# One attention pattern's float32 outputs kept in another order in SBUF: copies write rows, additions read at a step

**Trace summary.** The page is one execution under the profiler, slowest core; times in us unless marked ns, Lnnn a source line. Parts: engine busy times, 40 slices in busy tenths (PEclk is TensorE's granted clock), DMA queues, the critical chain, the costliest instruction groups (busy, mean ns, idle before and its releaser), DMA issues.

```text
span 2036.7 us, 30267 instructions; the slowest of 8 cores (2010.0 to 2036.7 us)
## 1 busy us (share of the span) xinstructions
PE 1677.2 (82%) x9428; PEld 820.5 (40%) x9568; DVE 1278.4 (63%) x2027; ACT 859.6 (42%) x1139; POOL 603.3 (30%) x672
## 2 busy tenths in 40 slices
PE   3788889576868772599988988998899999999995
PEld 1344444244545451144433433444444444434442
DVE  0344444355656561379489488588597697696882
ACT  0344444376767672155145135235234234333340
POOL 1000010110000000426345445445444543543534
PEclk9899999867777686699999999989999999999998
DMA  9378666343131106644053143143143232331321
GB/s 143 53 100 111 94 88 82 83 125 73 34 69 32 32 14 169 139 145 145 31 177 125 48 160 125 52 156 124 63 158 112 88 141 104 124 125 63 127 81 42
DMA packets 121932, 201.31 MB, mean 99 GB/s; under 512 B 54576, under 2 KB 96688, under 8 KB 110384
## 3 DMA queue, kind: packets, MB, share of 16 engines
q1 hardware_dynamic: 57760, 153.22, 22.0%
q0 software_dynamic: 26448, 33.56, 12.5%
q10 hardware_dynamic: 37568, 12.59, 2.9%
HBM read 203.54 MB, written 40.89 MB: 120 GB/s over the span
## 4 chain that ended last, share of the span: by engine, by line
PE 46%; DVE 22%; issue 17%; ACT 6%; DMA 3%; ACTq 2%; POOL 2%; DVEq 1%; another core or an unknown queue 1%; SPq 0%; POOLq 0%
PE pall L576 15%; PE pall L562 12%; PE pall L451 7%; PE pall L502 5%; ACT sb_pt L624 3%; DVE sb_ys L835 3%; DVE sb_ys L825 3%; DVE sb_ys L822 3%; PE pall L472 3%; PE pall L542 2%; DVE sb_ys L832 2%; PE pall L446 2%; DVE sb_oT L780 2%; DVE sb_xr L797 2%; ACTq L599 2%
## 5 line engine op out<-in xcount | busy, mean ns | idle before, releaser
L562 PE MATMUL pall<-sb_hT,sb_wu 128*128 128x512 bf16 x2746 | 641.7, 388 | 59.4 <-DVE sb_ys L835 53.2
L699 ACT ACTIVATE sb_ys<-pall,sb_cst 128x512 f32<-128x512 f32 x352 | 254.3, 773 | 478.8 <-PE pall L562 441.4
L562 PEld LDWEIGHTS pall<-sb_hT,sb_wu 128*128 128x128 bf16 x2816 | 277.5, 100 | 404.9 <-issue 97.5
L576 PE MATMUL pall<-sb_wd,sb_gT 128*128 128x512 bf16 x1383 | 303.9, 379 | 1.3
L624 ACT ACTIVATE sb_pt<-pall 128x1024 bf16<-128x1024 f32 (+1 forms) x236 | 236.0, 1014 | 138.8 <-PE pall L472 101.4
L915 POOL TENSOR_TENSOR sb_gT<-sb_ys 128x512 bf16<-128x512 f32 x176 | 192.3, 1093 | 226.1 <-ACT sb_ys L671 138.2
L502 PE MATMUL pall<-sb_pt,sb_vB 128*128 128x128 bf16 (+1 forms) x1176 | 171.1, 323 | 75.0 <-DVE sb_pt L745 25.4
L745 DVE TENSOR_TENSOR sb_pt<-sb_pt,sb_tabB 128x1024 bf16<-128x1024 bf16 (+1 forms) x172 | 116.5, 687 | 159.9 <-ACT sb_pt L624 159.8
L938 POOL TENSOR_TENSOR sb_xr<-sb_xr,sb_gb 128x1024 f32<-128x1024 f32 x64 | 150.9, 2358 | 211.4 <-DVE sb_xr L812 211.4
L451 PE MATMUL pall<-sb_xb,sb_w_in_bf 128*128 128x512 bf16 x804 | 190.1, 384 | 26.0 <-DMA sb_w_in_bf<-w_in 24.3
L576 PEld LDWEIGHTS pall<-sb_wd,sb_gT 128*128 128x128 bf16 x1408 | 137.5, 98 | 164.5
(11 more groups left out here) (75 smaller groups left out, 1465.5 us busy)
## 6 DMA issues: line engine op xcount, KB each, us to landing
sb_wu<-wup_d SPq DMA_DIRECT2D x88, 1024.0 KB, 4.7
sb_xr<-x SPq DMA_DIRECT2D x32, 512.0 KB, 7.0
y<-sb_xr SPq DMA_DIRECT2D x32, 512.0 KB, 2.9
wup_d<-w_up POOLq DMA_DIRECT2D x11, 1024.0 KB, 30.3
sb_xb<-xT POOLq DMA_DIRECT2D x8, 1024.0 KB, 16.3
accT_d<-sb_oT SPq DMA_DIRECT2D x64, 128.0 KB, 2.0
sb_at<-accT_d SPq DMA_DIRECT2D x8, 1024.0 KB, 7.3
sb_wd<-w_down POOLq DMA_DIRECT2D x2, 2816.0 KB, 56.2
```

The lines of the kernel that those rows point to most:

```text
L562: mm = pe.matmul(pall[:, pair_banks(u)[half], :], lhsT=wu[k % NWU][:, kc, off + half * 128:off + half * 128 + 128], rhs=hT[t % 2][:, kc, : ...
L576: mm = pe.matmul(pall[:, pair_banks(u)[h], :], lhsT=gT[:, j, i * 128:(i + 1) * 128], rhs=wd[:, j, h * 512:(h + 1) * 512], start=j == 0, st ...
L699: act.activation(out=ys[n % NY][:, half, 0:TT], in_=pall[:, pair_banks(PAIRS_T * t + i)[half], :], func=AF.Identity, scale=col(C_CW + cc * ...
```

**Old kernel.**

| what | value |
|---|---|
| time, median of 3 runs | 2035.11 us (2031.91 to 2137.48) |
| the profiled execution | 2038.24 us, span of its slowest core 2036.7 us |
| spans of the 8 cores | 2010.0 to 2036.7 us |
| busy in the span: PE, DVE, ACT, POOL | 82%, 63%, 42%, 30% |
| chain of waits, by engine | PE 46%, DVE 22%, issue 17%, ACT 6%, DMA 3% |

**Reference program.**

```python
B_PATTERNS = ((128, 1), (512, 4), (2048, 16))

def mixer_b(qb, kb, vb):
    for (w, r) in B_PATTERNS:
        ...                       # tokens of one residue modulo r attend to each other
        o, lse = banded_attention(qr, kr, vr, slope, w // r, r)
        outs.append(o ...)
        lses.append(lse ...)
    wts = jax.nn.softmax(jnp.stack(lses, 0), axis=0)
    o = jnp.sum(wts[..., None] * jnp.stack(outs, 0).astype(jnp.float32), axis=0)
```

**Patch.**

`acc32` holds, within each 2048 tokens, 16 rows of 128 elements, one for each residue, instead of the tokens in their order. The copies write 512 adjacent elements. The additions read element (i, r) of a tile at 128·r + i, that is, their inner loop of 16 goes at a step of one row (128 float32, 512 bytes) in `acc32`; PSUM and `osum` are walked in the order of the tokens as before.

```diff
         def acc_of(g, h):
             _p, _kind, n, c, _u0, _u1 = GROUPS[g]
-            part = acc32[:, h, 2048 * n:2048 * n + 2048].rearrange("p (i r) -> p r i", r=16)
-            return part[:, 4 * c:4 * c + 4, :]
+            return acc32[:, h, 2048 * n + 512 * c:2048 * n + 512 * c + 512]
+
+        def acc_by_token(t, h):
+
+            part = acc32[:, h, 2048 * (t // 4):2048 * (t // 4) + 2048].rearrange("p (r i) -> p i r", r=16)
+            return part[:, 32 * (t % 4):32 * (t % 4) + 32, :]
...
-                    act.activation(out=acc_of(i, 1), in_=pall[:, out_bank(i) + 1, :].rearrange("p (r i) -> p r i", r=4),
-                                   func=AF.Copy).then_inc(r16_act, 1)
+                    act.activation(out=acc_of(i, 1), in_=pall[:, out_bank(i) + 1, :], func=AF.Copy).then_inc(r16_act, 1)
...
-                        dve.tensor_copy(out=acc_of(i, 0), in_=pall[:, out_bank(i), :].rearrange("p (r i) -> p r i", r=4)
-                                        ).then_inc(r16_dve, 1)
+                        dve.tensor_copy(out=acc_of(i, 0), in_=pall[:, out_bank(i), :]).then_inc(r16_dve, 1)
...
                         for h in range(2):
-                            mm = dve.tensor_tensor(out=osum[k % 2][:, h, :], in0=pall[:, out_bank(i) + h, :],
-                                                   in1=acc32[:, h, t * TT:(t + 1) * TT], op=ALU.add)
+                            by_token = [v.rearrange("p (i r) -> p i r", r=16) for v in (osum[k % 2][:, h, :], pall[:, out_bank(i) + h, :])]
+                            mm = dve.tensor_tensor(out=by_token[0], in0=by_token[1], in1=acc_by_token(t, h), op=ALU.add)
                         mm.then_inc(sum_done, 1)
```

**Estimate beforehand.** The prediction took a ring of waits in mixer B, no engine full, to set the pace: 22 us for stepped reads less 5 us from copies makes 17 us slower, 2052 us. Predicted: 2050 us, range 2024 to 2066 us.

**Effect.** Change in run time: +0.65%.

With the change the kernel takes 2047.39 us in the median of 6 runs; the kernel before takes 2033.51 us beside it. The ratio is 1.0065, 95% interval 1.0047 to 1.0082: 13 us slower, between 10 and 17 us. Measured again later it was 1.0082 (1.0064 to 1.0100), 17 us.

What follows compares the result with a forecast made beforehand.

Steps and rivals of the forecast that it cites:

- the additions set the pace of the tiles: Mixer B: what an addition on VectorE gains or loses, the tile passes on nearly whole; ScalarE waits 42.8 us for additions.
- a ring of waits: Mixer B tiles: no engine full; ScalarE idles 1.42 us for VectorE's two additions, then does logarithms and the next exponentials.
- a stepped read costs what a stepped write costs: VectorE's 64 additions: each stepped read costs 0.35 us, as the stepped write does; 22 us in all, chance 0.6.
- The way to a much slower kernel: VectorE's additions: stepped read takes 1.35 us or more, adding 43 us; kernel at 2073 us; over 2% slower: chance 0.08.
- only a part of what the copies save reaches the end: 32 copies on either engine: each saves 0.35 us, 11 us per engine, but only 5 us counted as gain.
- The sum of 17 us: Whole kernel: 22 us for stepped reads less 5 us gained from the copies, so 17 us slower, 2052 us.

**Why the prediction was right.**

**The main cause.** The change moved a step from the writes of 32 copies on each of two engines into the reads of 64 additions on one. The stepped read makes an addition 1011 ns in place of 677 ns. With this alone changed, the kernel was 1.0103 times as long (1.0083 to 1.0122), 21 us slower; 64 times 0.334 us is 21.4 us. With the copies alone changed it was no slower (1.0002, and 0.9957 when measured again), by its medians 3 and 6 us faster. The full change is the sum, 13 us slower in one measurement and 17 us in the other.

**That the additions set the pace of the tiles: right.** The prediction said that no engine is full in mixer B, and that a tile is a ring of waits: ScalarE's logarithms and exponentials wait for VectorE's additions. Before, between 400 and 780 us, TensorE was busy 73% of the time, ScalarE 68% and VectorE 59% (core 4), and ScalarE stood waiting for the additions, 1.42 us in one tile. In the trace VectorE in turn waits 2.61 us for the first exponential behind the logarithms, which closes the ring. A tile's two additions grew by 0.67 us, ScalarE's wait from 1.42 to 2.10 us, and the tile from 7.72 to 8.39 us, so within the tiles nothing absorbed any of it. In the stretches of dilation 16 between them part seems to have been absorbed: with the additions alone changed these grew by 0.5 us in sum on a mean core, where three longer pairs of additions would make 2.0 (one execution of each kernel).

**That a stepped read costs what a stepped write costs: right, though a guess.** The forecast gave it 0.6, since no row of before had a stepped read on VectorE. It took the 0.35 us by which a copy that writes at a step was longer than one that writes a row (1028 against 682 ns) and put it on the additions: 22 us. Measured were 0.334 us for each, 21.4 us. That a read costs nearly what a write costs was not derived from anything, and no experiment here says why it does; in so far it was luck. The way to a much slower kernel, a stepped read of twice an addition's time, did not come: at steps of 16, 32, 128, 256 and 512 bytes an addition took 1.00 to 1.06 us.

A page bears on this. The Trainium skill, on the page "SBUF — State Buffer", in the section on the DMA port swizzle, says that SBUF has 16-byte cachelines, that it takes at least two hits in a line for the full bandwidth, and that an access which crosses to a new line pays a penalty. By that rule the cost begins where fewer than two of the elements fall into one line. This case's runs agree: 8 bytes of step (two float32 in a line) 1.27 us for two additions, 12 bytes 1.57 us, 16 bytes 2.01 us, and no more beyond. The same note gives 4 float32 as how far one can stride for free. Read as a step of 4 elements, 16 bytes, that does not hold here: it costs in full, and a step of 2 is free.

**That only a part of what the copies save reaches the end: right in size.** They save 11 us on VectorE and 15 us on ScalarE; the forecast let 5 us reach the end, a number that it did not work out; beside it stood only the 9.1 us that TensorE waited for VectorE's copies. With the copies alone changed, the stretches of dilation 16 are 5.1 and 5.3 us shorter on a mean core in two executions, while the tiles are unchanged, and the kernel was 3 and 6 us faster. TensorE's waits agree with it. With the copies alone changed (second execution, mean of the cores) those for VectorE's copies fell from 9.6 to 1.2 us, but those for ScalarE's copies rose from 4.8 to 8.2 us, so that 5.0 us are left. TensorE waits for both copies of a group, and the profile puts the wait down to the one that ended last; that a wait for VectorE's copy became one for ScalarE's would explain the rise, but was not tested.

**What was off.** ScalarE's copy was taken to gain the same 0.35 us as VectorE's; it gained 0.46 us (1053 to 593 ns), and the gain that reaches the end was near 5 us all the same. The sum of 17 us stands above the 13 us first measured by 4 us and meets the second. On the mean of the eight spans it is met: 2022.5 to 2039.9 us, 17.4 us, in the two executions first profiled, and 2019.8 to 2036.6 us, 16.8 us, over the executions of the second measurement (without one of the kernel before that lies off, at 2046.55 us). The time is that of the slowest core, and the slowest went only from 2036.7 to 2044.5 us in the two executions first profiled, since the cores of before lay 27 us apart there and those of after 12. That is scatter and no effect of the change: in other executions the cores lie 11 to 26 us apart before and 12 to 26 us after.

**What to carry to other kernels.**

When a layout must have a step somewhere, the busy time it costs says little; ask which engine is waited for where the step is paid. Here 26 us of busy time were removed and 21 us added, and the kernel was slower, for most of the removed part lay in slack, and the added part lay on a ring of waits that passed nearly all of it on. For float32 that VectorE reads from SBUF, look at the bytes between consecutive elements of the inner loop: keep them adjacent or at most 8 bytes apart, and let the large distance be that of the outer loop, where it was free.

**What the runs showed of the hardware.**

- A float32 addition of 128x512 on VectorE (one operand in PSUM, one in SBUF) takes 677 ns with the SBUF operand adjacent, as much at a step of 8 bytes (674 ns), 819 ns at 12 bytes, and 1.00 to 1.06 us at steps of 16, 32, 128, 256 and 512 bytes.
- The outer loop's distance is free: 16 rows of 32 adjacent elements, 512 bytes apart, took 677 ns.
- A copy from PSUM that writes at a step of 64 bytes instead of a row costs 0.35 us more on VectorE (1028 against 681 ns) and 0.46 us more on ScalarE (1053 against 593 ns).
